# The attention slot moved ahead of the split of weights, on VectorE and ScalarE

### Which function is being tuned?

```python
def fox_attention(q, k, v, cum):            # 16 heads, 256 tokens, 128 per head
    s = einsum('bhqd,bhkd->bhqk', q_i, k) * scale
    s = s + c_i[..., :, None] - cum[:, :, None, :]
    p = softmax(where(kpos <= qpos, s, NEG_INF))
    return einsum('bhqk,bhkd->bhqd', p, v)

q, z = split(rmsnorm(h, g_pre) @ w_in, 2)   # jobs "q" and "foxz"

def mla_attention(q_nope, q_rope, k_nope, k_rope, v):   # 16 heads
    s = (einsum(q_nope, k_nope) + einsum(q_rope, k_rope)) * scale
    p = softmax(where(mask, s, NEG_INF_2))
    return einsum('bhqk,bkhd->bqhd', p, v)

q  = rms_norm(cq, g_cq) @ w_uq              # jobs "uq0" to "uq3"
kv = rms_norm(ckv, g_ckv) @ w_ukv           # jobs "ukv0" to "ukv3"
g_a, g_b = split(sigmoid(bg), 2)            # jobs "ga" and "gb0" to "gb3"
```

### Which lines change?

`project` gets a `slot` argument on VectorE and ScalarE. It is called after the sum of the block's tile and ahead of the split. q and gb0 to gb2 of both hybrid layers pass their attention slot by it; gb3, foxz and the others stay as they are. TensorE's program, the buffers and the work itself are the same; the jobs stay unrolled.

```diff
--- before.py
+++ after.py
@@ -495,7 +495,7 @@
                 ins = act.activation(whi[n % SPL][:, c], raw[n % RAW][:, c], ACT.Copy)
                 ins.then_inc(w_hi_done if q == of - 1 else sem("w_hi_piece"), 1)
 
-            def project(key, side=None, held=False):
+            def project(key, side=None, held=False, slot=None):
                 b0 = JOBS[key][0]
 
                 def one(j, s):
@@ -517,10 +517,12 @@
                             act.wait_ge(acc_summed, t - 1)
                         act.activation(acctmp[:, par % 2, :], acc[par % 2][:, T:2 * T], ACT.Copy,
                                        scale=FOX_SCALE if key == (None, "q") else 1.0).then_inc(acc_low_copied, 1)
+                    if slot:
+                        slot(j)
                     if whole and split_ahead(key, j) and not (held and j == JOBS[key][2] - 1):
 
                         split_hi(j + (b0 + SPL), b0 + s + SPL)
-                blocks_of(act, key, one, side)
+                blocks_of(act, key, one, side or (slot and (lambda j: None)))
 
             def z_copy(j, t):
 
@@ -801,9 +803,10 @@
                 if j == 1:
                     act.wait_ge(sem("forget_1p"), 1)
                     act.activation(fcum[0:FOX_H, 1, :], fcum[0:FOX_H, 1, :], ACT.Ln).then_inc(sem("forget_ln"), 1)
+            def fox_slot_q(j):
                 if j >= FOX_FIRST:
                     attend_slot(0, fox_slot_at("q", j), FOX_H)
-            project((None, "q"), side=forget)
+            project((None, "q"), side=forget, slot=fox_slot_q)
 
             def z_gate(g, tiles=range(4), turn=0):
 
@@ -941,7 +944,7 @@
                                 swap_halves(head_tile(g, 4 + i), rtmp[:, i, :])
                     project((l, f"ukv{g}"), side=swap_side)
                     if g < MLA_G - 1:
-                        project((l, f"gb{g}"), side=lambda j: attend_slot(a0, HG * g + j - 1, MLA_H))
+                        project((l, f"gb{g}"), slot=lambda j: attend_slot(a0, HG * g + j - 1, MLA_H))
 
                 def ret_early():
                     act.wait_ge(sem("gated_back"), 16 * (l + 1))
@@ -1020,7 +1023,7 @@
                 if key in MOD_JOBS:
                     mod_step(MOD_JOBS.index(key), MOD_STEPS - 1, MOD_STEPS - 1)
 
-            def project(key, dest, rows=P, side=None, turn=lambda ap: ap, held=False):
+            def project(key, dest, rows=P, side=None, turn=lambda ap: ap, held=False, slot=None):
                 b0, _, nb, _ = JOBS[key]
                 mod = MOD_JOBS.index(key) if key in MOD_JOBS else None
                 if mod is not None:
@@ -1049,9 +1052,11 @@
                         else:
                             dve.tensor_tensor(out=dest(jt), in0=turn(acc[par % 2][0:rows, 0:T]),
                                               in1=turn(acctmp[0:rows, par % 2, :]), op=ALU.add).then_inc(acc_summed, 1)
+                    if slot:
+                        slot(j)
                     if whole and split_ahead(key, j) and not (held and j == JOBS[key][2] - 1):
                         split_lo(j + (b0 + SPL), b0 + s + SPL)
-                blocks_of(dve, key, one, side)
+                blocks_of(dve, key, one, side or (slot and (lambda j: None)))
                 if mod is not None:
                     dve.wait_ge(mod_reduced, 4 * (mod + 1))
                     l, c = divmod(mod, MOD_CHUNKS)
@@ -1490,7 +1496,7 @@
                             shift=lambda n, i: cumcol[:, n, i:i + 1])
             split_x("pre1", stg_half, xs, 3)
             split_held((None, "f"))
-            project((None, "q"), lambda j: tile(w3, j), side=forget)
+            project((None, "q"), lambda j: tile(w3, j), side=forget, slot=fox_slot_q)
 
             def silu_mul(base, g, z, gate, x):
 
@@ -1628,7 +1634,7 @@
                     if g == 0:
                         dve.wait_ge(sem("ga_away"), 16 * (l + 1))
                     if g < MLA_G - 1:
-                        project((l, f"gb{g}"), lambda j: w3[:, HG * g + j, :], side=lambda j: mla_slot(HG * g + j - 1))
+                        project((l, f"gb{g}"), lambda j: w3[:, HG * g + j, :], slot=lambda j: mla_slot(HG * g + j - 1))
 
                 def ret_early():
                     dve.wait_ge(sem("gated_back"), 16 * (l + 1))
```

### What does the profiler show before the change?

How to read it: one execution, slowest core, us unless ns; L and a number is a source line. 1 busy time by engine, 2 the same in 40 slices (tenths; PEclk the granted TensorE clock), 3 DMA queues, 4 the chain that set the end, 5 groups by cost and what they waited for, 6 DMA issues and landing times. The chain is left out here.

```text
span 3264.0 us, 49946 instructions
## 1 busy us (share of the span) xinstructions
PE 3053.0 (94%) x20078; PEld 2639.7 (81%) x20078; DVE 2237.0 (69%) x2663; ACT 1490.0 (46%) x1816; POOL 108.0 (3%) x206
## 2 busy tenths in 40 slices
PE   6999997999999799999998999979999999999997
PEld 5898886877888588888887888868888888778886
DVE  7687878678755658656766677764755776665565
ACT  5464454334445344345444444443434544454443
POOL 0000000000000000000000000000000000000000
PEclk9999998999999899999999999999999999999999
DMA  5324674766545357746653477655744566445543
GB/s 214 123 100 142 244 264 165 281 253 218 179 167 177 148 211 272 249 156 219 240 211 131 181 275 272 217 185 192 282 176 162 194 251 216 146 153 222 187 174 116
DMA packets 103600, 649.86 MB, mean 199 GB/s; under 512 B 11632, under 2 KB 12656, under 8 KB 39664
## 3 DMA queue, kind: packets, MB, share of 16 engines
q1 hardware_dynamic: 71712, 512.31, 44.2%
q0 software_dynamic: 28528, 105.92, 9.0%
q10 hardware_dynamic: 3168, 28.84, 2.2%
HBM read 632.34 MB, written 14.68 MB: 198 GB/s over the span
## 5 line engine op out<-in xcount | busy, mean ns | idle before, releaser
L1754 PE MATMUL acc<-xs,whi 128*128 128x512 f32 x6192 | 2210.7, 401 | 79.2 <-DVE xs L1105 65.0
L1756 PE MATMUL acc<-xs,wlo 128*128 128x256 f32 x6192 | 1739.2, 281 | 0.0
L1754 PEld LDWEIGHTS acc<-xs,whi 128*128 128x128 f32 x6192 | 1168.5, 189 | 375.0 <-issue 47.0
L992 DVE TENSOR_TENSOR wlo<-raw,whi 128x2048 fp32r<-128x2048 f32 x459 | 1051.7, 2291 | 499.6 <-ACT whi L488 498.5
L1756 PEld LDWEIGHTS acc<-xs,wlo 128*128 128x128 f32 x6192 | 1174.5, 190 | 1.0
L488 ACT ACTIVATE whi<-raw 128x2048 fp32r<-128x2048 f32 x459 | 875.4, 1907 | 114.3 <-PE acc L1715 114.2
L518 ACT ACTIVATE acctmp<-acc 128x256 f32<-128x256 f32 x467 | 178.1, 383 | 1067.1 <-PE acc L1756 1049.4
L1050 DVE TENSOR_TENSOR w<-acc,acctmp 128x256 f32<-128x256 f32 (+1 forms) x392 | 168.7, 431 | 357.8 <-ACT acctmp L518 357.5
L1014 DVE SCALAR_TENSOR_TENSOR modacc<-modw,cact,modacc 128x1024 f32<-128x1024 f32 x192 | 245.4, 1278 | 13.0 <-DMA modw<-in_modstream 11.6
L1715 PE MATMUL acc<-whi,xs 128*128 128x512 f32 x768 | 242.1, 394 | 10.6 <-DVE w L1044 7.8
L1715 PEld LDWEIGHTS acc<-whi,xs 128*128 128x128 f32 x768 | 145.6, 190 | 45.0 <-issue 11.3
(11 more groups left out here) (282 smaller groups left out, 2296.9 us busy)
## 6 DMA issues: line engine op xcount, KB each, us to landing
raw<-in_wstream SPq DMA_DIRECT2D x483, 1024.0 KB, 4.8
modw<-in_modstream POOLq DMA_DIRECT2D x192, 512.0 KB, 4.6
residual<-h ACTq DMA_DIRECT2D x2, 2048.0 KB, 6.4
ga_gate<-w ACTq DMA_DIRECT2D x2, 2048.0 KB, 10.5
gated_retention<-w ACTq DMA_DIRECT2D x2, 2048.0 KB, 9.5
h<-gated_retention ACTq DMA_DIRECT2D x2, 2048.0 KB, 11.4
h<-residual ACTq DMA_DIRECT2D x2, 2048.0 KB, 10.8
ga_w<-ga_gate ACTq DMA_DIRECT2D x8, 512.0 KB, 9.3
```

Of the source, the lines that this page charges most:

```text
L992: dve.tensor_tensor(out=wlo[s % SPL][:, :], in0=raw[s % RAW][:, :], in1=whi[s % SPL][:, :].bitcast(F32), op=ALU.subtract).then_inc(w_lo_do ...
L1754: pe.matmul(acc[par % 2][0:cols, :], whi[w][:, c:c + cols], x_split[:, k, :, :], start=(k == 0), stop=False, skip_group_check=True)
L1756: mm = pe.matmul(acc[par % 2][0:cols, 0:T], wlo[w][:, c:c + cols], x_split[:, k, 0, :], start=False, stop=(k == kts - 1), skip_group_check ...
```

### What were the times without the change?

| | |
|---|---|
| median of 3 runs | 3266.3 us (3261.25 to 3456.76) |
| profiled execution, own time | 3265.66 us |
| its span | 3264.0 us |
| granted TensorE clock, mean of the span | 0.979 |
| TensorE matmul busy | 3053.0 us (94%) |
| VectorE busy | 2237.0 us (69%) |
| ScalarE busy | 1490.0 us (46%) |
| step of the modulation sum on VectorE (line 1014) | mean 1278 ns, 192 of them |
| split on ScalarE (line 488), on VectorE (line 992) | means 1907 ns and 2291 ns, 459 each |

### Did it help?

The kernel now needs 0.56% more time.

| | before | after |
|---|---|---|
| median | 3266.3 us | 3287.2 us (3278.1 to 3290.8, 5 runs) |
| ratio, 95% interval | | 1.0056 [1.0031, 1.0082] |
| profiled execution, own time / span | see above | 3281.9 / 3280.2 us |

What follows compares the result with a forecast made beforehand. TensorE set q's pace; the change was to make a longer serial VectorE-ScalarE chain there. About 13 us lost in q plus 4 us in six gate jobs, none regained later, gave 3282 us, range 3267 to 3298.

Steps and rivals of the forecast that it cites:

- that chain: In q, ScalarE's exponentials wait for VectorE's maximum and its split for them: about 8.8 us a block against TensorE's 7.47.
- the 4.5 us: In q, the low part's lead over TensorE's block; VectorE's split starting later was to eat 3.9 us of it.
- each further block would cost 1.35 us: In q, the loss in each of the 12 further blocks with a slot: 16 us in all, less 0.6.
- had allowed 0.07: In q's block, the allowance for overlap of neighbours: summed lengths of 8.87 us taken as about 8.8.
- the modulation step of 1.28 us: In q, VectorE's next modulation step, counted as the last part of each block's chain: 1.28 us by the table.
- VectorE's last store: At the end of q, TensorE waits for the last slot's store, which was to come 3.2 us earlier against its sum.
- the gate jobs' turn: In the gate jobs, a chain without modulation step: about 7.5 us, the length of TensorE's block with its slot.
- their edges: At the gate jobs' edges, a loss of 0 to 1.5 us each: 4 us for six jobs.
- The prediction's way to the other side: Whole kernel: more overlap, q bound by TensorE, only earlier stores and small tiles count; 3256 us; over 2% faster: 0.01.

### Why was the prediction right, and where it was off?

The change moved no work. It moved the attention slot (on VectorE masking and maximum, on ScalarE the exponentials) ahead of the split of the next weights, and so closed a chain through both engines: ScalarE does its exponentials, which wait for VectorE's maximum, ahead of its own split, which VectorE's split and its next sum wait for. That is the main cause: with the slot moved on VectorE alone the kernel took 3247.4 us (0.9937 of before), with the slot moved on both engines 3287.2 us (1.0056), so the whole loss, and more, comes from ScalarE's half. In q the chain is a loop that became longer than TensorE's block (8.55 us against 7.47); behind the gate jobs it makes one sum late that TensorE waits for (3.96 us in place of 2.92). The Trainium skill lists ScalarE's and VectorE's queues as strictly first in, first out (TensorE: Matmul & The Clock Gate, the table at its head). The trace agrees: in the changed kernel ScalarE sits idle for 5.12 us ahead of the exponentials, while the split behind them lacks nothing (the load of its block was issued some 30 us earlier and took some 5 us, and TensorE had ended with the buffer).

- The prediction named that chain, put it at about 8.8 us a block in q against TensorE's 7.47, and concluded that the 4.5 us by which the low part had been ready ahead of TensorE would be used up and that each further block would cost 1.35 us. The path was right, the size a little too large: measured are 8.55 us, 1.1 us above TensorE's pace, and TensorE waits 0.8 us ahead of nearly every block. Adding whole lengths over-counted: neighbours on one engine overlap, and that took 0.3 us off the turn where the prediction had allowed 0.07. With one term moved out of the loop into VectorE's idle time, the modulation step of 1.28 us, the turn measured 7.37 us, and q took 110.6 us where it had taken 111.9 before the change and 122.1 after it.
- At the end of q TensorE's reduction waits for VectorE's last store, and the prediction said that this store, which now comes earlier against the last sum, gives back 3.2 us. Counted from a point ahead of the first slot, VectorE reached the last sum of q 12.9 us late and TensorE the reduction 9.5 us late: 3.4 us came back. q lost 10.2 us by the first slot of the next job. About 13 were predicted, though its own terms, 15.6 less 3.2, add up to 12.4; the difference lies in the turns, which had made the last sum 12.9 us late where 15.6 were counted.
- It said that the gate jobs' turn, without the modulation step, is as long as TensorE's block, so that only their edges lose, 4 us for six. The first half held: the gate jobs' blocks differ by 0.3 us at most. The edge was mis-sized: 9.0 us. The uq job behind a gate job has four small tiles in its first block and two accumulators, so TensorE stands still until VectorE has added the first tile. That sum is queued behind VectorE's split, and the split had become later: a wait of 3.96 us in place of 2.92, six times, which is 6.2 us. The other 2.8 us came by TensorE's clock, of which the prediction had no term. That the longer wait caused them is not shown: with the new order in q alone these waits were 2.9 us as before, and yet the six jobs took 90.4 us, where they had taken 88.0, with TensorE busy for 64.8 us in place of 62.4.
- The errors in q (2 to 3 us too much) and at the edges (5 us too little) cancelled in part, and stages that the change did not touch took 3 us less. That the total, 3282 us, lies so near the measured 3287.2 is partly luck. With the new order in q alone the kernel took 3279.1 us (1.0025 of before), with it in the gate jobs alone 3281.0 us (1.0040).
- The prediction's way to the other side (3256 us), that the chain overlaps more and stores and small tiles come earlier, was real as to the stores and tiles, but it belongs to VectorE's half of the change: with the slot moved on VectorE alone the wait in the uq jobs fell from 2.92 to 1.61 us and TensorE's wait for the store from 5.36 to 2.18 us. ScalarE's half turned it round.

Not assigned to a cause are some 3 us that the profiled execution after the change saved in stages whose program is the same; launches of the kernel before, beside the experiments, lie between 3261.8 and 3278.6 us.

### What carries over to other kernels?

Before reordering work on two engines that feed each other, write down the whole loop: which instruction of one waits for which of the other, in program order, over one turn, and compare its length with the pace of the engine that leads. Work of which the other engine's next step is the consumer (here ScalarE's split) goes ahead of work that itself waits for the other engine. Where the program's order allows it, reorder one engine at a time (here VectorE's order could move alone): the same move took 0.6% off on VectorE alone and cost 0.6% on both.

### What did the hardware show that was not expected?

A shorter wait of TensorE gave back more than its own length. In the six uq jobs behind gate jobs a wait of 1.6 us, with the slot moved on VectorE alone, left the granted clock at 1.00 in all six, that is at 2.4 GHz. With 2.9 us, in the kernel before and in the one with the new order in q alone, it came out between 0.78 and 0.88 in eleven of twelve jobs; with 4.0 us, in the changed kernel, between 0.79 and 0.89 in all six. Of the 16.5 us between 88.0 and 71.5 us for the six jobs 8.6 went with the clock. The Trainium skill describes the clock the same way round: the slow level is the default and activity releases it (TensorE: Matmul & The Clock Gate, Part 1: The HAM clock gate). The trace agrees as far as it goes: in uq1 of the first layer before the change the granted clock is 1.00 in the 3.0 us of matmuls ahead of the wait, 0.50 (1.2 GHz) in the 5.6 us of matmuls behind it, and near full again from there on (0.96 in the 4.2 us that follow). That a wait of 4.0 us costs more of the clock than one of 2.9 us is not shown: TensorE was busy for 65.1 us with the one, for 62.4 and 64.8 us with the other.
